# Spreading small attention products over four slabs, shortening the warm-up, and taking the last norm on token partitions

## The edit

- The tail's values are no longer formed inside slab 17. One channel block (three products) is formed ahead of the retention values of each of slabs 18 to 21. The copy and the low part of their result move from slab 17 and 18 to slabs 22 and 23, and the output projection waits for them. Since the forgetting heads' values are now read until slab 21, the turned values of retention get buffers of their own.
- Six warm-up products at the start of the program become four.
- The last norm: the last residual is formed in two halves of 128 tokens; the sums of squares come out with tokens on partitions (two columns), so root and reciprocal work on 128x2. Two diagonal matrices of the factors and two matmuls by ones spread the factors over all partitions again, in PSUM, from where the output is scaled.
- The output is scaled and stored in five parts (1, 2, 2, 2 and 1 blocks of 128 channels) where there were three (3, 3, 2).

```diff
-OUT_PARTS = [(0, 3), (3, 6), (6, 8)]
+OUT_PARTS = [(0, 1), (1, 3), (3, 5), (5, 7), (7, 8)]
-WARM_UP = 6
+WARM_UP = 4
...
-        vT2 = vT[:, :, :].rearrange("p b n -> p (b n)").rearrange("p (h n) -> p h n", h=RET_H)
+        vT2 = [s1("prob")[:, 0:3 * P], s1("prob")[:, 3 * P:], s1("qz")[:, 0:3 * P], s1("lf")]
...
             def residual_tail(p, m, b, n, t):
                 act.wait_ge(acc_done, 8 * p + m - 1)
-                act.wait_ge(evac_done, n)
-                square(p, m, b, t)
+                if isinstance(p, int) and p in FINAL and isinstance(m, int) and m == DC - 1:
+                    act.wait_ge(last_half, 1)
+                    act.activation(sq[:, b, t:t + P], h[:, m, t:t + P], ACT.Square).then_inc(sq_half, 1)
+                    act.wait_ge(evac_done, n)
+                    act.activation(sq[:, b, t + P:], h[:, m, t + P:], ACT.Square).then_inc(sq_ready, 1)
+                    act.wait_ge(sq_half, 1)
+                    act.wait_ge(sq_ready, 8 * p + 8)
+                else:
+                    act.wait_ge(evac_done, n)
+                    square(p, m, b, t)
...
-                if s == FOX_AT[TAIL] + 3:
-                    fox_hi(TAIL)
+                if s == RET_V + RET_H:
+                    fox_hi(TAIL)
...
-            sqrt_stat(FINAL[0], T_B)
+            act.wait_ge(stat_mm, FINAL[0] + 1)
+            act.activation(tok[:, :], X[3][:, 0:2], ACT.Sqrt, scale=1.0 / D, bias=eps[:, 0:1]).then_inc(root_ready, 1)
...
+            def last_residual(bank, n, coef):
+                dve.wait_ge(mm_done, n)
+                for b, (done, k) in enumerate(((last_half, 1), (evac_done, 2))):
+                    own = h[:, DC - 1, T_B + P * b:T_B + P * b + P]
+                    dve.scalar_tensor_tensor(own, W[bank][:, T_B + P * b:T_B + P * b + P], coef, own, ALU.mult,
+                                             ALU.add).then_inc(done, k)
...
-                if s - 4 in FOX_AT:
+                if s - 4 in FOX_AT[:FOX_PAIRS]:
                     fox_lo(FOX_AT.index(s - 4))
+                if s == RET_V + RET_H + 1:
+                    fox_lo(TAIL)
...
-            norm_factor(FINAL[0], T_B)
-            dve.wait_ge(r_ready, FINAL[0] + 1)
+            dve.wait_ge(root_ready, 1)
+            dve.reciprocal(tok[:, :], tok[:, :]).then_inc(tok_ready, 1)
+            dve.wait_ge(tok_ready, 1)
+            for b in range(2):
+                dve.tensor_scalar(diag[:, b, :], ident, tok[:, b:b + 1], None, ALU.mult).then_inc(diag_ready, 1)
+            dve.wait_ge(rep_mm, 1)
             for a, e in OUT_PARTS:
                 dve.wait_ge(gain_done, e)
-                factor = rinv[:, META:T].rearrange("p (k n) -> p k n", k=1).to_broadcast([P, e - a, SEQ])
+                factor = X[2][:, 0:SEQ].rearrange("p (k n) -> p k n", k=1).to_broadcast([P, e - a, SEQ])
                 dve.tensor_tensor(h[:, a:e, META:T], h[:, a:e, META:T], factor, ALU.mult).then_inc(out_ready, 1)
...
-            def last_stat(p, t):
+            def last_stat(p):
                 pe.wait_ge(acc_done, 8 * p + 7)
-                pe.matmul(X[3][:, t:T], ones, acc[:, t:], start=True, stop=False, skip_group_check=True)
+                for b in range(2):
+                    mm(X[3][:, b:b + 1], acc[:, T_B + P * b:T_B + P * b + P], ones[:, 0:1], b == 0)
+                pe.wait_ge(sq_half, 1)
+                mm(X[3][:, 0:1], sq[:, 1, T_B:T_B + P], ones[:, 0:1], False)
                 pe.wait_ge(sq_ready, 8 * p + 8)
-                pe.matmul(X[3][:, t:T], ones, sq[:, 1, t:], start=False, stop=True, skip_group_check=True).then_inc(stat_mm, 1)
+                mm(X[3][:, 1:2], sq[:, 1, T_B + P:], ones[:, 0:1], False).then_inc(stat_mm, 1)
+                for b in range(2):
+                    pe.wait_ge(diag_ready, b + 1)
+                    ins = mm(X[2][:, P * b:P * b + P], ones, diag[:, b, :], b == 0)
+                ins.then_inc(rep_mm, 1)
...
-            def tail_values(k):
-                c = k - 3
-                if c == 0:
-                    pe.wait_ge(ft_ready, FOX_PAIRS + 1)
-                if c >= 0:
-                    w = 2 * (T - 2 * P)
-                    for b in range(3):
-                        r = BLK[b][1] - BLK[b][0]
-                        ins = mm(X[3][:, FOX_W + w * c:FOX_W + w * c + w], vT[0:r, b, P * c:P * c + P],
-                                 probT[0:r, 0, P * b + w * c:P * b + w * c + w], b == 0)
-                    if c == CC - 1:
-                        ins.then_inc(fo_mm, 1)
+            def tail_values(c):
+                w = 2 * (T - 2 * P)
+                for b in range(3):
+                    r = BLK[b][1] - BLK[b][0]
+                    ins = mm(X[3][:, FOX_W + w * c:FOX_W + w * c + w], vT[0:r, b, P * c:P * c + P],
+                             probT[0:r, 0, P * b + w * c:P * b + w * c + w], b == 0)
+                if c == CC - 1:
+                    ins.then_inc(fo_mm, 1)
...
             def ret_values(hd):
...
+                tail_values(hd)
                 for b in range(3):
...
-                    project(s // 4, s % 4, x_rhs(first_token(s)), t=first_token(s),
-                            between=tail_values if s == FOX_AT[TAIL] + 3 else None)
+                    project(s // 4, s % 4, x_rhs(first_token(s)), t=first_token(s))
...
             fox, ret = a_rhs(T_A)[CC:DC], a_rhs(T_A)[0:CC]
+            pe.wait_ge(fo_lo, FOX_PAIRS + 2)
```

More of the change, by code:

```diff
@@ L202, in build @@
         eps = sb("eps", [P, 3])
+        tok = sb("tok", [P, 2])
         acc = sb("acc", [P, T])
@@ L242, in build @@
         prod = s2("prod").rearrange("p (b n) -> p b n", b=2)
+        diag = kpad[:, 0, 0:2 * P].rearrange("p (b n) -> p b n", b=2)
         fin_acc, fin_r = u[:, 0, CONV_K - 1:], u[:, 1, CONV_K - 1:]
@@ L303, in build @@
             sem(x) for x in ("sig_ready", "mix_ready", "mix_hi", "mix_lo"))
-        gain_done, out_ready, out_sent = sem("gain_done"), sem("out_ready"), sem("out_sent")
+        gain_done, last_half, sq_half, root_ready, tok_ready, diag_ready, rep_mm, out_ready, out_sent = (
+            sem(x) for x in ("gain_done", "last_half", "sq_half", "root_ready", "tok_ready", "diag_ready", "rep_mm",
+                             "out_ready", "out_sent"))
         block = ctx.enter_context(nc.Block())
@@ L677, in ret_vT @@
                     act.wait_ge(rs_ready, 3 * hd + 2)
-                act.activation(vT2[:, hd, :], X[2][:, 0:3 * P], ACT.Copy).then_inc(rt_ready, 1)
+                act.activation(vT2[hd], X[2][:, 0:3 * P], ACT.Copy).then_inc(rt_ready, 1)
             def ret_square(hd):
@@ L1012, in group @@
                         if j % 2 and t == T_B and p in FINAL and isinstance(i, int) and j == 3:
-                            residual(p, DC - 1, j - 1, 4 * (g + i) + j + 1, 2, coef, t)
+                            last_residual(j - 1, 4 * (g + i) + j + 1, coef)
                         elif j % 2 and t == T_B:
@@ L1719, in ret_scores @@
                     if i == 0 and b == 2:
-                        pe.wait_ge(fo_lo, FOX_PAIRS + 2)
+                        pe.wait_ge(fo_lo, FOX_PAIRS)
                     for part in range(2):
@@ L1734, in ret_values @@
                     pe.wait_ge(rs_ready, 6)
+                tail_values(hd)
                 for b in range(3):
                     r = BLK[b][1] - BLK[b][0]
-                    ins = mm(X[3][:, RET_FROM[b]:T], vT2[0:r, hd, P * b:P * b + P],
+                    ins = mm(X[3][:, RET_FROM[b]:T], vT2[hd][0:r, P * b:P * b + P],
                              decays[hd // 2][0:r, hd % 2, RET_AT[b]:RET_AT[b] + T - RET_FROM[b]], b == 0)
@@ L1909, in _ @@
                 layer(l, T_B if l == LAYERS - 1 else 0)
-            last_stat(FINAL[0], T_B)
+            last_stat(FINAL[0])
 def tiles(w, cols):
```

## The program it belongs to

```python
def hybrid_mixer(h, w_in, forget_b, ret_norm_g, w_out, valid):
    proj = jnp.einsum('bld,de->ble', h, w_in)
    rq, rk, rv, rg, fq, fk, fv, ff = jnp.split(proj, SPLIT_POINTS, axis=-1)
    o_r = retention(...rq, rk, rv...)                       # 4 heads, values 128 wide
    o_r = o_r * lax.rsqrt(jnp.mean(o_r * o_r, axis=-1, keepdims=True) + EPS)
    o_r = o_r.reshape(B, L, RET_V) * ret_norm_g * jax.nn.silu(rg)
    log_f = jax.nn.log_sigmoid(ff + forget_b)
    o_f = forgetting_attention(...fq, fk, fv, log_f...)     # 8 heads, 64 wide, softmax over keys
    return jnp.einsum('ble,ed->bld', jnp.concatenate([o_r, o_f], axis=-1), w_out)

def rmsnorm(x, g):                                          # the last operation, before h[:, N_META:]
    y = x * lax.rsqrt(jnp.mean(x * x, axis=-1, keepdims=True) + NORM_EPS)
    return y * g
```

## The kernel as it stood

| | us |
|---|---|
| time, median of 3 runs | 1494.29 (1492.92 to 1494.32) |
| profiled execution, its own time | 1498.08 |
| span of its trace | 1496.3 |
| TensorE busy | 1484.9 (99% of the span) |
| VectorE busy | 1035.3 (69%) |
| ScalarE busy | 761.1 (51%) |
| GpSimd busy | 483.3 (32%) |

### One profiled run, no edit

One profiled execution on the slowest core, in us unless ns is written; L12 is line 12 of the kernel. 1 busy time (PEld: TensorE's weight loads), 2 busy tenths in 40 slices (PEclk: granted clock), 3 DMA queues, 4 the chain that ended last, 5 costly groups with the idle time before them and its releaser, 6 DMA issues.

```text
span 1496.3 us, 31178 instructions
## 1 busy us (share of the span) xinstructions
PE 1484.9 (99%) x11533; PEld 1437.0 (96%) x11533; DVE 1035.3 (69%) x1562; ACT 761.1 (51%) x1078; POOL 483.3 (32%) x198
## 2 busy tenths in 40 slices
PE   9999999999999999999999999999999999999997
PEld 7989999989999999999999999999999989999986
DVE  6427888757756768889765644755548888877853
ACT  6536555555444445457554444444435547644453
POOL 5532000433434403510234443434420640044452
PEclk9989999999999999999999999999999999999999
DMA  7324566655556546345555654656544545555662
GB/s 261 118 81 152 173 194 180 221 165 155 182 173 197 176 128 184 118 123 166 174 182 169 203 182 135 178 173 187 196 151 143 154 127 159 171 180 184 196 223 98
DMA packets 65820, 250.97 MB, mean 168 GB/s; under 512 B 7248, under 2 KB 8656, under 8 KB 65744
## 3 DMA queue, kind: packets, MB, share of 16 engines
q1 hardware_dynamic: 65744, 249.92, 53.3%
HBM read 248.84 MB, written 1.05 MB: 167 GB/s over the span
## 4 chain that ended last, share of the span: by engine, by line
PE 98%; DVE 1%; issue 0%; ACT 0%; DVEq 0%; ACTq 0%
PE W L1448 27%; PE W L1450 26%; PE W L1449 26%; PE W L1527 5%; PE XP L1552 4%; PE W L1526 3%; PE XQ L1552 2%; PE W L1495 1%; PE W L1496 1%; PE W L1497 1%; PE XQ L1474 0%; PE XQ L1653 0%; PE XP L1558 0%; PE XQ L1705 0%; DVE rinv L865 0%
## 5 line engine op out<-in xcount | busy, mean ns | idle before, releaser
L402 POOL TENSOR_TENSOR wlo<-raw,whi 128x1024 fp32r<-128x1024 f32 (+1 forms) x183 | 480.4, 2626 | 1001.9 <-ACT whi L453 1001.9
L1448 PE MATMUL W<-xh,whi 128*128 128x272 f32 (+2 forms) x2400 | 693.0, 289 | 0.0
L1450 PE MATMUL W<-xh,wlo 128*128 128x272 f32 (+2 forms) x2400 | 687.3, 286 | 0.0
L1449 PE MATMUL W<-xl,whi 128*128 128x272 f32 (+2 forms) x2400 | 685.9, 286 | 0.0
L453 ACT ACTIVATE whi<-raw 128x1024 fp32r<-128x1024 f32 (+1 forms) x437 | 481.8, 1109 | 132.9 <-PE W L1450 107.0
L1448 PEld LDWEIGHTS W<-xh,whi 128*128 128x128 f32 x2400 | 452.6, 189 | 4.1 <-issue 2.7
L1449 PEld LDWEIGHTS W<-xl,whi 128*128 128x128 f32 x2400 | 452.7, 189 | 0.3
L1450 PEld LDWEIGHTS W<-xh,wlo 128*128 128x128 f32 x2400 | 452.9, 189 | 0.0
L859 DVE TENSOR_TENSOR wlo<-raw,whi 128x1024 fp32r<-128x1024 f32 (+1 forms) x253 | 336.0, 1329 | 79.8 <-ACT whi L453 79.6
L1448 PE MATMUL W<-ax,whi 128*128 128x272 f32 (+2 forms) x838 | 240.8, 287 | 0.1
L1450 PE MATMUL W<-ax,wlo 128*128 128x272 f32 (+2 forms) x838 | 240.5, 287 | 0.0
(11 more groups left out here) (245 smaller groups left out, 1207.6 us busy)
## 6 DMA issues: line engine op xcount, KB each, us to landing
raw<-in_w SPq DMA_DIRECT2D x358, 512.0 KB, 3.6
raw<-in_w SPq DMA_DIRECT2D x80, 704.0 KB, 4.1
h<-in_hT SPq DMA_DIRECT2D x4, 272.0 KB, 4.9
scr<-in_cst SPq DMA_DIRECT2D x1, 1000.0 KB, 9.8
out<-h SPq DMA_DIRECT2D x2, 384.0 KB, 2.7
raw<-in_w SPq DMA_DIRECT2D x2, 256.0 KB, 3.9
cst<-in_cst SPq DMA_DIRECT2D x1, 472.0 KB, 7.7
out<-h SPq DMA_DIRECT2D x1, 256.0 KB, 3.1
```

The lines of the kernel that those rows point to most:

```text
L402: pool.tensor_tensor(wlo[:, j, 0:cols], raw[:, j, 0:cols], whi[:, j, 0:cols].bitcast(F32), ALU.subtract).then_inc(lo_ready[j], 1)
L1448: pe.matmul(out, whi[:, j, w], mh, start=start and k == 0, stop=False, skip_group_check=True)
L1449: pe.matmul(out, whi[:, j, w], ml, start=False, stop=False, skip_group_check=True)
L1450: ins = pe.matmul(out, wlo[:, j, w], mh, start=False, stop=stop and k == len(rhs) - 1, skip_group_check=True)
```

## On the chip

About level: a run takes 0.2% less time than it did.

The changed kernel takes 1492.37 us, median of 21 executions (1491.83 to 1494.74); the kernel before, timed beside it, 1494.29 us, median of 21 (1492.92 to 1500.27). The ratio is 0.998 with a 95% interval of 0.9972 to 0.9988. The medians are 1.92 us apart, the means 3.05 us (1495.60 and 1492.55). That the medians and the means differ by such unlike amounts is what the rest of this text explains.

What follows compares the result with a forecast made beforehand. TensorE, busy for 99% of the span, was taken as the bound. Savings of 4.7 (clock), 0.7 (start) and 1.2 (end) sum to 6.6 us, less a little for a possible clock drop at slab 18: 1488.0 us, range 1486.2 to 1491.2.

Steps and rivals of the forecast that it cites:

- a clock fall that goes away: Behind slab 17: TensorE's clock stays at 1.2 GHz for 10 us; removing that saves 4.7 us on the path.
- The feared fall at slab 18: A head's tail products before slab 18's values and scores could drop the clock there; chance 0.35, about 2.3 us.
- the forecast's way to be slower: Four warm-up products leave the clock low through the first slab, and it falls again at slabs 18 and 19: about 1498.
- The warm-up, 0.7 forecast: At the start: two products fewer free up to 1.7 us; 0.7 counted, as first split weights and inputs arrive shortly behind.
- The end, 1.2 forecast: Serial chain at the end: first store starts some 1.4 us earlier; five parts cost more issues, so 1.2 us kept.

## Afterwards

### Why the prediction was wrong

The forecast was 1488.0 us, most of its gain (4.7 us) from a clock fall that goes away, the rest from a shorter warm-up and a shorter end. Measured was 1492.37, against 1494.29 before: 1.92 us less, and outside the forecast range of 1486.2 to 1491.2.

**Main cause: the median of the kernel before did not contain the clock fall.** The change does remove the fall of TensorE's clock to half behind slab 17: with the tail's products in slab 17 the clock fell in part of the executions (20 of 56 of the kernel before, told by their times and, in 35 of them, by the mean clock as well; 16 of 36 of three variants that left the products there; of the six executions profiled, the two with such times show the fall and the other four do not), and with the products spread over slabs 18 to 21 in none of 32. An execution with the fall costs 4.3 to 5.0 us more, close to the 4.7 that were worked out from 10.0 us at half clock. But an effect that strikes one execution in three hardly moves the median: here by 0.17 us, from 1494.12 without those executions to 1494.29 with them. Spreading the tail alone gave 1493.85 us, where the executions of the kernel before without the fall stand at 1493.70: no gain shows there.

**What the 1.92 us are.** They are these 0.17 and 1.75 between the executions without the fall (1494.12 to 1492.37). Most of the 1.75 is the new end (last norm and five stores together): alone, it took the executions without the fall from 1493.70 to 1492.30 us (1.4). The means of before and after stand 3.05 us apart, and here the fall counts: the group means of before are 4.61 us apart (1494.06 and 1498.67), a third of that is 1.54, and 1494.06 to the changed kernel's mean of 1492.55 is 1.52.

**The step that failed** is the one that took the clock fall as a cost of every execution: "10.0 us shrink by 0.47 of their length: 4.7 us, on TensorE, so on the path". The price was right and the frequency was left out; it was taken as 1. The profile had a warning: the profiled execution's own time was 1498.08 us, and the three timed executions ended at 1494.32. Those 3.8 us, about the price of the fall, pointed to an execution of another kind than the timed ones. Both times were known ahead of the forecast, and the prediction took 4.7 us seen in the one off the median of the others.

**The feared fall at slab 18** (a head's tail products in front of values and scores, chance 0.35) did not come: the granted clock was 1.00 from 80 to 104 us in the changed kernel's profile, and 0 of 32 executions show the fall. Nor did four warm-up products leave the clock low at the start, the forecast's way to be slower: it was 1.00 from 0 to 13 us.

**The warm-up, 0.7 forecast,** gave 0.5 alone (1493.20 against 1493.70) and nothing on top of the new norm (1492.25 against 1492.30). The profiles bear out a small gain: the last product of the last slab ended at 1481.33 and 1481.47 us in the two profiles with four warm-up products and no fall, at 1481.49 and 1481.78 with six. Where the rest goes is shown in part. In the changed kernel's profile slab 3 began 1.1 us earlier than before (19.92 against 21.01), and slab 4 then waited 0.43 us for VectorE to empty an earlier slab's result; in the two other profiles with four products there was no such wait, and slab 3 began at 20.52 and 20.54, against 20.73 to 21.01 in the three with six. Groups of six executions spread over 0.8 us, so the 0.5 is not exact, and it is not clear of the scatter.

**The end, 1.2 forecast,** was about right in size by the times, 1.4 between the medians of executions without the fall, and too high by the changed kernel's own profile. These 1.4 are uncertain by about half a microsecond, as the times of before without the fall lie in two halves with the median in the gap between them (11 up to 1493.48, 11 from 1493.93). In the profiles the stretch from the last product to the end was 10.1 us with the old end, 8.9 with the new norm and stores alone and 9.4 in the changed kernel, so 1.2 and 0.7 shorter; the first store, forecast some 1.4 us earlier behind the last residual, was so by 1.3 and 0.8. The reciprocal fell from 1.76 to 0.18 us, the first output part from 0.96 to 0.42. The price of what comes in was forecast too low for the changed kernel: the two diagonal products and two matmuls were put at 1.0 us, but there the matmuls alone cost 1.24, where TensorE's clock had fallen to half after an idle microsecond; they cost 0.72 with the new norm and stores alone, where it had not. And the root waited behind the gain copy of 0.51 us on ScalarE's queue, which the forecast left out.

**Why the clock falls in some executions and not in others** is not settled. In two profiles with the products in slab 17, one with the fall and one without, the four groups of products start at the same spacing, 1.27 us. Nor does the time since the start of the span decide it: the first group starts at 84.00 and 84.40 us in the two profiles with the fall, and at 84.27 and 84.78 in the two with the products in slab 17 and no fall. The Trainium skill, "TensorE: Matmul & The Clock Gate", section "Part 1: The HAM clock gate (the 'warmup' mystery)", says that the window in which activity is judged runs freely and does not restart with the kernel, so that where a change of clock lands varies from run to run. The runs agree in so far as the clock fell in 20 of 56 executions of one kernel and not in the others; no run here shows where in such a window slab 17 lay. Nor was it tried whether the narrow columns or the interleaving with a slab's steps is what brings the clock down.

### What to carry to other kernels

Before a loss that a profile shows is priced, compare the profiled execution's own time with the timed ones: if it stands outside them by about that loss, the loss may belong to some executions only, and then a median will hardly show its cure. List the single times and the mean clock of each; two groups with a gap and two clock values tell how often it strikes, and mean and tail of the times show what removing it is worth. With the light TensorE products spread over four slabs the clock stayed up behind slab 17 in all 32 executions; between the kernel before and the changed one the spread of the times went from 7.4 to 2.9 us, though the median hardly moved.

### What was not expected of the hardware

The same program on the same chip had its TensorE clock fall to half for some 10 us in 13 of 35 executions and not in the other 22, at 4.7 us each, as read from their times and mean clocks (0.994 or 0.995 against 0.998 or 0.999) and from one profile. At the end of the program, with the new norm, the two small matmuls behind an idle microsecond found the clock at half in two profiles (1.24 us each) and still full in another (0.72 us).
